# Score products placed ahead of the transposes of the probabilities in the visits of the first block's attention

### What is the reference?

```python
proj = h @ w_in[l]
# q_a, k_a, v_a, q_b, k_b, v_b, gates are slices of proj
# differential attention, per block of 128 queries
s = einsum('bqhcd,bkhcd->bhcqk', qi, k) * scale - slopes * dist
p = softmax(s)
a = p[:, :, 0] - lam * p[:, :, 1]
o = einsum('bhqk,bkhe->bqhe', a, v)
...
# neighbourhood attention, per row of the grid
s = einsum('bqhd,bikhd->bhqik', qr, kb) * scale + bias
p = softmax(where(col_in, s, NEG))
o = einsum('bhqik,bikhd->bqhd', p, vb)
...
merged = g_a * (y_a @ w_branch_a[l]) + g_b * (y_b @ w_branch_b[l])
x = x + rmsnorm(merged @ w_out[l], post_mix_w[l])
```

### What was edited?

In the tuple that sorts the steps of a slot, `pair` moves from behind `share` to ahead of `turn_p`. In the six slots that hold both, TensorE now runs the eight score instructions first and the transposes of the former pair's probabilities behind them. The tuple sorts the slots of the second block too, but no `pair` stands in those. `pair` is a step of TensorE alone; the order of the steps on the other engines stays as it was.

```diff
@@ -248,7 +248,7 @@
         q[11 + e].append(do("share", "na", i))
         q[12 + e].append(do("turn_p", "na", i))
         q[13 + e] += [do("pv", "na", i), do("heads_out", "na", i)]
-    FIRST_OF = ("q_b_turn", "k_b_turn", "pv", "da_out", "heads_out", "turn_p", "combine", "share", "pair", "score",
+    FIRST_OF = ("q_b_turn", "k_b_turn", "pv", "da_out", "heads_out", "pair", "turn_p", "combine", "share", "score",
                 "da_norm", "da_heads", "turn_y")
     order = lambda slot: sorted(slot, key=lambda st: FIRST_OF.index(st[1]) if st[1] in FIRST_OF else -1)
     q = [order(slot) for slot in q]
```

### What did one profiled run look like?

How to read it: one execution, slowest core, us unless ns; L and a number is a source line. 1 busy time by engine, 2 the same in 40 slices (tenths; PEclk the granted TensorE clock), 3 DMA queues, 4 the chain that set the end, 5 groups by cost and what they waited for, 6 DMA issues and landing times.

```text
span 760.5 us, 10179 instructions
## 1 busy us (share of the span) xinstructions
PE 751.5 (99%) x3847; PEld 618.9 (81%) x3847; DVE 481.9 (63%) x744; ACT 402.9 (53%) x610; POOL 55.1 (7%) x129
## 2 busy tenths in 40 slices
PE   9999999999999999999999999999999999999997
PEld 7887877888888888888898887877888888888886
DVE  5586767566855655765386886566765565656643
ACT  5646766544653535544378555667355454444522
POOL 1100100000460000000032000200002000000000
PEclk9999999999999999999999999999999999999999
DMA  8856363555755655645575463452554655655641
GB/s 313 267 193 218 116 191 116 191 177 165 229 168 185 213 163 177 219 153 181 154 247 156 134 214 112 118 164 85 188 185 162 206 177 174 203 188 155 211 139 56
DMA packets 57199, 134.32 MB, mean 177 GB/s; under 512 B 7815, under 2 KB 13246, under 8 KB 57150
## 3 DMA queue, kind: packets, MB, share of 16 engines
q1 hardware_dynamic: 56496, 132.14, 53.6%
q10 hardware_dynamic: 654, 1.53, 0.6%
HBM read 132.60 MB, written 1.05 MB: 176 GB/s over the span
## 4 chain that ended last, share of the span: by engine, by line
PE 90%; DVE 4%; ACT 3%; issue 2%; POOL 0%; ACTq 0%; DVEq 0%; POOLq 0%
PE acc L1077 80%; PE aux L1002 4%; PE aux L1142 1%; ACT weights_high L669 1%; PE aux L1173 1%; ACT probs L824 1%; PE acc L1068 1%; DVE probs L1652 1%; PE aux L1275 1%; DVE probs L1615 1%; PE aux L1195 0%; PE aux L991 0%; PE aux L1204 0%; DVE gates L1438 0%; DVE weights_low L1362 0%
## 5 line engine op out<-in xcount | busy, mean ns | idle before, releaser
L1077 PE MATMUL acc<-weights_high,h_high 128*128 128x512 f32 (+1 forms) x720 | 231.7, 397 | 1.0 <-ACT k_latent L748 0.8
L1362 DVE SCALAR_TENSOR_TENSOR weights_low<-weights_raw,gain_columns,weights_high 128x1024 fp32r<-128x1024 f32 (+3 forms) x189 | 218.4, 1190 | 13.9 <-ACT weights_high L669 13.7
L1077 PE MATMUL acc<-weights_high,h_low 128*128 128x512 f32 (+1 forms) x720 | 224.5, 388 | 0.0
L1077 PE MATMUL acc<-weights_low,h_high 128*128 128x512 f32 (+1 forms) x720 | 223.9, 387 | 0.0
L669 ACT ACTIVATE weights_high<-weights_raw,gain_columns 128x1024 fp32r<-128x1024 f32 (+3 forms) x188 | 195.4, 1075 | 20.6 <-DMA weights_raw<-in_w_in_dram 8.9
L1077 PEld LDWEIGHTS acc<-weights_low,h_high 128*128 128x128 f32 x720 | 134.4, 188 | 28.0
L1077 PEld LDWEIGHTS acc<-weights_high,h_low 128*128 128x128 f32 x720 | 134.2, 188 | 27.8 <-DVE h_low L1381 0.4
L1077 PEld LDWEIGHTS acc<-weights_high,h_high 128*128 128x128 f32 x720 | 129.6, 188 | 28.5 <-issue 4.7
L1359 DVE TENSOR_TENSOR weights_low<-weights_raw,weights_high 128x1024 fp32r<-128x1024 f32 x68 | 81.0, 1220 | 35.6 <-ACT weights_high L669 35.5
L669 ACT ACTIVATE weights_high<-weights_raw 128x1024 fp32r<-128x1024 f32 x68 | 69.7, 1057 | 49.6 <-DMA weights_raw<-in_ffn_w_down_dram 21.3
L1851 POOL TENSOR_SCALAR stats<-stats 128x1 f32<-128x1 f32 (+1 forms) x15 | 7.7, 511 | 614.5 <-ACT row L682 285.5
(11 more groups left out here) (267 smaller groups left out, 678.1 us busy)
## 6 DMA issues: line engine op xcount, KB each, us to landing
weights_raw<-in_w_in_dram SPq DMA_DIRECT2D x59, 512.0 KB, 5.2
weights_raw<-in_w_gate_dram SPq DMA_DIRECT2D x44, 256.0 KB, 3.3
weights_raw<-in_w_up_dram SPq DMA_DIRECT2D x44, 256.0 KB, 4.1
weights_raw<-in_w_down_dram SPq DMA_DIRECT2D x22, 512.0 KB, 4.7
weights_raw<-in_ffn_w_gate_dram SPq DMA_DIRECT2D x44, 256.0 KB, 3.4
weights_raw<-in_ffn_w_up_dram SPq DMA_DIRECT2D x44, 256.0 KB, 4.2
weights_raw<-in_ffn_w_down_dram SPq DMA_DIRECT2D x22, 512.0 KB, 4.9
weights_raw<-in_w_out_dram SPq DMA_DIRECT2D x16, 512.0 KB, 4.6
```

The source lines that it names most:

```text
L1077: i = nc.tensor.matmul(acc[:, 2 * t + b, 0:width], lhs[:, k0, sl], w[:, u % RING, base + d:base + d + width], start=(kt == 0 and n == 0), ...
L1362: i = nc.vector.scalar_tensor_tensor(lo[:, u % RING, c], raw[:, u % RING, c], gcol[:, g:g + 1], hi[:, u % RING, c].bitcast(F32), ALU.mult, ...
```

### What were the times without the change?

| what | value |
|---|---|
| time, median of 3 runs | 762.38 us (762.16 to 762.46) |
| the profiled execution's own time | 762.25 us |
| its span | 760.5 us |
| granted clock | 0.998 |
| PE busy | 751.5 us (99%) |
| DVE busy | 481.9 us (63%) |
| ACT busy | 402.9 us (53%) |
| DMA moved | 134.32 MB, mean 177 GB/s |

### Did it help?

New time over old: 0.9983, so close to no change.

| | before | after |
|---|---|---|
| median, 20 runs each | 762.50 us (762.16 to 763.34) | 761.11 us (760.72 to 762.13) |
| profiled execution, span | 762.25 us, 760.5 us | 761.61 us, 759.9 us |
| PE busy | 751.5 us (99%) | 749.9 us (99%) |
| granted clock | 0.998 | 0.999 |

The ratio is 0.9983 (95% interval 0.9977 to 0.9989): faster by 1.4 us, 0.17%.

The account below looks back on a forecast made before the run. The prediction took TensorE, busy for 99% of the span, to bound the kernel. Waits of 1.4 us and changeovers of 0.2 us summed to -1.6 us, from 762.38 to 760.8 us, range 760.0 to 761.6.

Parts of the forecast that it names:

- both waits vanish in both visits: In the last two neighbourhood-attention visits, the transposes' waits of 0.40 and 0.30 us go behind the scores: 1.4 us gained.
- The changeovers: Ahead of the scores, TensorE's 0.17 us changeover may go in some of six visits: bound 1.0 us, counted 0.2.
- The bank: In the waiting visits, the y_low subtraction frees the scores' bank about 0.4 us earlier, so they do not wait.
- The way to the other side: All six visits: later transposes hold ScalarE, TensorE waits about 0.5 us each, 3 us in all: about 764 us; slower 0.08.
- begin about when they do now: VectorE's next logits, which wait for the transposes, keep about their start, so nothing downstream should lengthen; no size given.

### Why was the prediction right in its mechanism, and which term was too large?

The prediction was 760.8 us, from 762.38: a gain of 1.6 us, of which 1.4 were waits of TensorE hidden in two visits and 0.2 changeovers (the idle time where TensorE passes from one kind of work to the next). The measured time is 761.11 us (before: 762.50 beside it), inside the range of 760.0 to 761.6. The gain is 0.17%; more than 0.2% had been given a chance of 0.50.

A visit is the attention work of one slot, between two products; six visits hold both the scores and the transposes. It is measured from the start of the last low pass (low weights times high) in front of it to the start of the first high-by-low pass behind it. Where a stretch is named, it runs from the first scores of the attention to the end of the slot behind the sixth visit, where the next product starts; the swap in all six made it 1.29 us shorter.

**Main cause, shown.** In two visits of the neighbourhood attention the transposes of the probabilities waited for VectorE's scaling. With the scores in front, TensorE works through that wait, and both visits went from 3.53 us to 3.00. With the swap made in those two visits alone the kernel took 761.35 us against 762.48, 1.13 us less, where the swap in all six gained 1.39. With the scalings moved ahead on VectorE instead, and TensorE's order untouched, it took 761.57 us. With both it took 761.41, no better than the swap alone, since both remove the same wait.

**The step that missed: "both waits vanish in both visits: 2 x 0.70 = 1.4 us".** They vanish, but they were worth 2 x 0.47, 0.94 us. The 0.40 and 0.30 us of idle time that the trace before shows in front of the transposes are idle times of PEld, the weight loads, and behind a product such a load runs ahead of its matmul while the product's last pass still streams. In the kernel before, a visit without a wait looks like this:

```profile
103.16 0.62 PE L1077 MATMUL acc<-weights_low,h_high 128*128 128x512 f32 x2
103.39 1.02 PEld L1173 LDWEIGHTS aux<-ident,probs 128*128 128x128 f32 x8
103.61 1.03 PE L1173 MATMUL aux<-ident,probs 128*128 128x128 f32 x8
```

The load starts 0.22 us ahead of its matmul, and the matmul 0.45 us behind the start of the last low pass. The Trainium skill, "TensorE: Matmul & The Clock Gate", section "Architectural detail: the array is 16× 32×32, not 1× 128×128", says that TensorE can pull weight loads ahead of matmuls in flight; the trace agrees, as this load starts at 103.39 us, inside the low pass of 103.16 to 103.78. In the waiting visit the load idled 0.40 us, but the first transpose started at 112.62, 0.59 us behind its low pass at 112.03: only 0.14 us late, as the low pass was streaming for most of the load's idle time. The second wait, in the middle of the transposes, was paid in full: the eight took 1.38 us instead of 1.03, 0.35 more. That makes 0.49 us, and with only VectorE's scalings moved ahead the visit became 0.47 us shorter.

**The changeovers, 0.2 us counted.** The prediction had the idle 0.17 us ahead of the scores go in some visits. The term was about right, the reason was not. The 0.17 us did not go: in front of the scores the loads now idle 0.35 us, and the 0.33 us behind the scores stay, now in front of the transposes. All the same each of the four visits without a wait became 0.04 to 0.06 us shorter (3.05 to 3.00 us in the first neighbourhood visit), and with the swap in those four alone the stretch fell by 0.26 us; the time, 0.37 us less, is inside the noise there. Which part of the new order gives the 0.05 us was not separated. For six visits it is about 0.3 us. With 0.94 it gives 1.24 us, beside 1.29 in the trace and 1.39 in the medians. So the term of the waits was 0.46 us too large and this one about 0.1 too small, and the range was wide enough to hold the difference.

**The bank.** The scores write into a bank of PSUM that VectorE's y_low subtraction has to have read first, and the prediction said that they would not wait for it. That held: in the kernel after the subtraction ended at 112.30 us, the scores began at 113.03, 0.55 us behind the start of the last low pass, as in the first neighbourhood visit (0.54). The prediction had them begin about 0.2 us behind it, at 112.2, and end near 113.4; at the measured distance they would have ended near 113.7. That cost nothing, as in the kernel after the second scaling ended at 113.75 us and the scores at 114.16.

**The way to the other side.** The prediction gave 764 us if ScalarE, held at the copies of the later transposes, made its exponentials and weight splits late. No such slip came. In a visit of the differential attention ScalarE's copies came 2.08 us behind the low pass instead of 0.87, but the exponentials behind them began 3.00 us behind it in both kernels, as they wait for VectorE's logits, and those began 2.19 us behind it in both. ScalarE's timeline in that visit, before:

```profile
73.39 0.66 ACT L837 ACTIVATE probs_T<-aux 128x256 f32<-128x256 f32 x2 [0.97 <-PE aux L1173]
75.52 0.51 ACT L824 ACTIVATE probs<-probs,stats 128x256 f32<-128x256 f32 x1 [1.47 <-DVE stats L1615]
```

and after:

```profile
75.24 0.66 ACT L837 ACTIVATE probs_T<-aux 128x256 f32<-128x256 f32 x2 [2.12 <-PE aux L1173]
76.16 0.51 ACT L824 ACTIVATE probs<-probs,stats 128x256 f32<-128x256 f32 x1 [0.26 <-DVE stats L1615]
```

(the low passes start at 72.52 and 73.16). The copies used up 1.21 of the 1.47 us in which ScalarE idled anyway; 0.26 us are left. In the neighbourhood visits nothing is left. ScalarE's timeline in the first of them, after (low pass at 103.66):

```profile
105.96 1.09 ACT L837 ACTIVATE probs_T<-aux 128x512 f32<-128x512 f32 x2 [2.29 <-PE aux L1173]
106.93 0.51 ACT L824 ACTIVATE probs<-probs,stats 128x256 f32<-128x256 f32 x1
```

Here the exponentials follow straight upon the copies. They still began earlier against the low pass, 3.27 us behind it instead of 3.44, as the logits began earlier too (2.41 us instead of 2.62; in the two waiting visits 2.42 instead of 3.11). So that VectorE's logits "begin about when they do now" held in the differential attention, and in the neighbourhood attention they began earlier.

### What carries over to other kernels?

An idle time of the weight loads is not an idle time of the matmuls: price a wait by the distance between the starts of the matmul passes around it, against a place in the same trace where the same instructions run without the wait. Work that does not need the awaited data can be put in front of the wait, or the data can be made earlier on the engine that makes them; here both removed the same microsecond, so only one of them is needed. Before instructions are moved back on the bounding engine, look at how much idle time their consumers have: here, in the differential attention, 1.47 us for a delay of 1.21.

### What was not expected of the hardware?

The releaser named beside an idle time can name a semaphore that no longer held anything up. After the change the loads of the transposes show an idle time of 0.33 us put down to VectorE's scalings. In the kernel with the swap and with VectorE's scalings moved ahead, the scalings were done over two microseconds before, and the same 0.33 us stand there as issue; TensorE's timeline of that kernel:

```profile
112.85 0.73 PEld L1142 LDWEIGHTS aux<-k_b_T,q_b_T 64*128 64x128 f32 x8 [0.35 <-issue]
113.92 0.86 PEld L1173 LDWEIGHTS aux<-ident,probs 128*128 128x128 f32 x8 [0.33 <-issue]
```

It goes with the step from the scores (64 rows) to the transposes (128 rows): behind the scores the next load starts together with its matmul, where behind a product it starts 0.22 us ahead. Why that is so was not tried.
